# Feed-forward input weights as unsplit fp32 in four column tiles of the array

### What does this kernel compute?

```python
h = layer_norm(ALPHA * x + mix @ lw['w_o'], lw['ln1_w'], lw['ln1_b'])
ff_gate, ff_up = jnp.split(h @ lw['w_ffn_in'], 2, axis=-1)
y = layer_norm(ALPHA * h + (jax.nn.silu(ff_gate) * ff_up) @ lw['w_ffn_out'], lw['ln2_w'], lw['ln2_b'])
```

### What was edited?

The feed-forward input weights are no longer split, and neither is the stationary h. The weights are laid out in five pairs of a gate and an up chunk, 512 columns each, and a tail of 256 gate and 256 up columns. In a pair, h is padded from 72 to 96 rows and stands as three groups of 32; each fp32 matmul takes one group and 128 weight columns and writes one quarter of the partitions of the bank, so that four in a row use the four 32-column tiles of the array. The output of a chunk is 128x384 and is evicted and transposed in this form. The tail is multiplied in fp32 with all 72 rows and 512 columns in one matmul. The slabs of the output weights are split three slabs ahead, and their products and the rest of the kernel stay as they were.

```diff
-    chunks += [("o", KT // 2)] + [(f"ff{i}", 2) for i in range(NCH_FF)] + [("out", FT // 2)]
+    chunks += [("o", KT // 2)] + [(f"{x}{i}", 2) for i in range(NPAIR) for x in ("fg", "fu")] + [("ft", 2)] + [("out", FT // 2)]
...
+NATIVE = [name for name, _ in CHUNKS if name[0] == "f"]
+SPLIT = [u for name, _ in CHUNKS if name not in NATIVE for u in SLABS[name]]
...
-            steps += [step for step in (("split", u + 2), ("rest", u + 2)) if u + 2 < N_SLABS and step not in placed]
+            ahead = [v for v in (u + 2, u + 3) if v in SPLIT and v - u == (3 if v in SLABS["out"] else 2)]
+            steps += [(what, v) for v in ahead for what in ("split", "rest")]
...
+            def tiled(name, i, x):
+
+                u = SLABS[name][i]
+                raw_ready(pe, u)
+                bank, w = (take(name) if i == 0 else bank_of(name)), RAW[SLOT[u]]
+                for kt in range(4):
+                    k = 4 * i + kt
+                    for r in range(3):
+                        for q in range(4):
+                            s, g = (2 * r + q // 2, q % 2) if r < 2 else (q, 2)
+                            mm = pe.matmul(bank[32 * q:32 * q + 32, P * r:P * r + P], x[:, k, 32 * g:32 * g + 32],
+                                           w[:, kt, P * s:P * s + P], start=(k == 0 and r == 0), stop=(k == KT - 1),
+                                           skip_group_check=True)
+                if i == 0:
+                    mm.then_inc(slab_used, 1)
+                else:
+                    done(mm, name)
+
+            def tail(name, i, x):
...
+                for kt in range(4):
+                    k = 4 * i + kt
+                    mm = pe.matmul(bank[0:T, :], x[:, k, 0:T], w[:, kt, :], start=(k == 0), stop=(k == KT - 1),
+                                   skip_group_check=True)
...
@@ scalar
-                        act.activation(SG[i % 2][:], bank_of(name)[0:T, 0:256], ACT.Tanh, scale=0.5).then_inc(S["silu"], 1)
+                        act.activation(SG[i % 2][:], bank_of(name)[:, 0:384], ACT.Tanh, scale=0.5).then_inc(S["silu"], 1)
...
                     for i in range(2):
-                        halves([f"hT{i}"], [HH[:, 4 * i:4 * i + 4, :]], "hT_hi")
+                        full(act, f"hT{i}")
+                        free(copy(HT[:, 4 * i:4 * i + 4, 0:T], by_head(bank_of(f"hT{i}")[:, 0:4 * T])), f"hT{i}")
...
@@ vector
-                        free(dve.scalar_tensor_tensor(out=HID[i % 2][:], in0=g[:], scalar=0.5, in1=bank[0:T, 256:512],
+                        free(dve.scalar_tensor_tensor(out=HID[i % 2][:], in0=SG[i % 2][:], scalar=0.5,
+                                                      in1=bank_of(name)[:, 0:384], op0=ALU.mult, op1=ALU.mult), name)
```

More of the change, by code:

```diff
@@ L35 @@
 FT = FF // P
-NCH_FF = FF // 256
+NPAIR = FF // 512
+TP = 96
 LN_EPS, RMS_EPS = 1e-5, 1e-6
@@ L91 @@
     "up_hg1": [[("ev", "up_hg1")]],
[L92 to L105, removed]
+    "o": [[("ev", "gate_hg1"), ("mix", 1)], [], [], [("turn_keys",), ("states",), ("ev", "o"), ("ln1",)]],
+    "fg0": [[("new_states",)], [("ev", "fg0")]],
+    "fu0": [[], [("ev", "fu0")]],
+    "fg1": [[], [("ev", "fg1"), ("hid", 0)]],
+    "fu1": [[], [("ev", "fu1")]],
+    "fg2": [[], [("ev", "fg2"), ("hid", 1)]],
+    "fu2": [[], [("ev", "fu2")]],
+    "fg3": [[], [("ev", "fg3"), ("hid", 2)]],
+    "fu3": [[], [("ev", "fu3")]],
+    "fg4": [[], [("ev", "fg4"), ("hid", 3)]],
+    "fu4": [[], [("ev", "fu4")]],
+    "ft": [[("hid", 4)], [("ev", "ft")]],
+    "out": [[], [("hid", NPAIR)], [], [], [], [], [], [], [], [], [("ev", "out")]],
 }
@@ L112, in schedule @@
              ("ln_rows",), ("stats", "own")]
-    placed = [step for lists in AFTER.values() for after in lists for step in after]
     for name, n in CHUNKS:
         for i, u in enumerate(SLABS[name]):
-            steps += [step for step in (("split", u + 2), ("rest", u + 2)) if u + 2 < N_SLABS and step not in placed]
+            ahead = [v for v in (u + 2, u + 3) if v in SPLIT and v - u == (3 if v in SLABS["out"] else 2)]
+            steps += [(what, v) for v in ahead for what in ("split", "rest")]
             steps += [("mm", name, i)] + AFTER.get(name, [[]] * n)[i]
@@ L368, in build_layer @@
         HIDL = over("hidden_lo", [P, FT, T], F32R)
-        HH = over("h_hi", [P, KT, T], F32R)
-        HL = over("h_lo", [P, KT, T], F32R)
+        HT = over("h_T", [P, KT, TP])
         HR = over("h_rows", [T, D])
-        HID = [sb(f"hidden_rows{i}", [T, 256], F32, xs0 + 1024 * i) for i in range(2)]
-        SG = [sb(f"silu_rows{i}", [T, 256], F32, xs0 + 4096 + 1024 * i) for i in range(2)]
+        HID = [sb(f"hidden_rows{i}", [P, 384], F32, xs0 + 1536 * i) for i in range(2)]
+        SG = [sb(f"silu_rows{i}", [P, 384], F32, xs0 + 4096 + 1536 * i) for i in range(2)]
+        HIDT = sb("hidden_tail", [T, 256], F32, xs0 + 3072)
+        SGT = sb("silu_tail", [T, 256], F32, xs0 + 7168)
         assert at <= mix0
@@ L388, in build_layer @@
             "exp_done", "p_done", "o_hi", "o_lo", "qms_zero", "pair_done", "kd_done", "ho_sq", "ho_sum",
-            "ho_std", "ho_done", "hg_gate", "gate_used", "mix_done", "mix_hi", "mix_lo", "hT_hi",
-            "hT_lo", "silu", "hid_rows", "hid_hi", "hid_lo", "stored", "mem_stored", "y_stored", "new_state",
+            "ho_std", "ho_done", "hg_gate", "gate_used", "mix_done", "mix_hi", "mix_lo", "h_pad", "silu", "hid_rows", "hid_hi", "hid_lo", "stored", "mem_stored", "y_stored", "new_state",
             "h_norm", "rstd", "x_scaled", "state_tiles", "y_norm")}
@@ L423, in slab_done, with nth, hi_of @@
                 full(eng, what)
+        def nth(u):
+            return SPLIT.index(u)
+        def hi_of(u):
+            return WH[nth(u) % NHI]
         def raw_ready(eng, u):
@@ L437, in build_layer @@
         POOL_NORMS = (1, 3)
-        pool_slabs = [u for u in range(N_SLABS) if u not in DVE_ALONE]
+        pool_slabs = [u for u in SPLIT if u not in DVE_ALONE]
         def dve_tiles(u):
@@ L456, in split_ready @@
             def split_ready(u):
-                pe.wait_ge(w_hi, u + 1)
-                pe.wait_ge(w_lo, u + 1)
+                pe.wait_ge(w_hi, nth(u) + 1)
+                pe.wait_ge(w_lo, nth(u) + 1)
                 if u not in DVE_ALONE:
@@ L473, in rows_of @@
                     return (HIDH, HIDL) if name == "out" else (MIXH, MIXL)
-                return (HH, HL) if name[:2] == "ff" else (XOH, XOL)
+                return XOH, XOL
             def own(name, i):
@@ L479, in own @@
                 split_ready(u)
-                wh, wl = WH[u % NHI], WL[SLOT[u]]
+                wh, wl = hi_of(u), WL[SLOT[u]]
                 xh, xl = rows_of(name)
@@ L488, in own @@
                     pe.wait_ge(S["mix_lo"], i // 2 + 1)
-                elif name == "ff0":
-                    pe.wait_ge(S["hT_lo"], i + 1)
                 if name in ("o", "out"):
                     if name == "out":
-                        pe.wait_ge(S["hid_lo"], i + 1)
+                        pe.wait_ge(S["hid_lo"], i // 2 + 1)
                     end = 2 * len(slabs) - 1
@@ L522, in own, with ff @@
                     mm.then_inc(slab_used, 1)
+            def tiled(name, i, x):
[15 more added lines that the diff above has]
+            def tail(name, i, x):
+                u = SLABS[name][i]
+                raw_ready(pe, u)
+                bank, w = (take(name) if i == 0 else bank_of(name)), RAW[SLOT[u]]
+                for kt in range(4):
+                    k = 4 * i + kt
+                    mm = pe.matmul(bank[0:T, :], x[:, k, 0:T], w[:, kt, :], start=(k == 0), stop=(k == KT - 1),
+                                   skip_group_check=True)
+                if i == 0:
+                    mm.then_inc(slab_used, 1)
+                else:
+                    done(mm, name)
+            def ff(name, i):
+                if name == "fg0":
+                    pe.wait_ge(S["h_pad"], 1)
+                    freed(pe, f"hT{i}")
+                (tail if name == "ft" else tiled)(name, i, HT)
             def mem(name, i):
@@ L573, in _ @@
                 elif what == "mm":
-                    (mem if rest[0][:3] == "mem" else own)(*rest)
+                    (mem if rest[0][:3] == "mem" else ff if rest[0][0] == "f" else own)(*rest)
                 elif what == "xT":
@@ L594, in _ @@
                         u, cols = SLABS["hf"][k // 4], slice(P * h, P * h + P)
-                        mm = three(bank[:, 0:NPREV], WH[u % NHI][:, k % 4, cols], WL[SLOT[u]][:, k % 4, cols],
+                        mm = three(bank[:, 0:NPREV], hi_of(u)[:, k % 4, cols], WL[SLOT[u]][:, k % 4, cols],
                                    XPH[:, k, :], XPL[:, k, :], k == 0, k == KT - 1)
@@ L605, in _ @@
                         u = SLABS["hi"][k // 4]
-                        mm = three(bank[0:n, :], XPH[:, k, t0:t0 + n], XPL[:, k, t0:t0 + n], WH[u % NHI][:, k % 4, :],
```

(90 more changed lines are left out.)

### What does the profiler show before the change?

The page is one execution under the profiler, slowest core; times in us unless marked ns, Lnnn a source line. Parts: engine busy times, 40 slices in busy tenths (PEclk is TensorE's granted clock), DMA queues, the critical chain, the costliest instruction groups (busy, mean ns, idle before and its releaser), DMA issues.

```text
span 375.4 us, 4193 instructions; the slowest of 8 cores (360.4 to 375.4 us)
## 1 busy us (share of the span) xinstructions
PE 338.8 (90%) x1560; PEld 230.9 (62%) x1560; DVE 287.4 (77%) x278; ACT 187.1 (50%) x195; POOL 171.1 (46%) x126
## 2 busy tenths in 40 slices
PE   8985979979999999999991999889798999999992
PEld 3784847846897868875660765555555666665660
DVE  2479879997499990007790597999899999999976
ACT  2546185752421221234860237946574867868630
POOL 1243335965000000029999332626356566666980
PEclk9896888877888678888886699999999999999998
DMA  7997377687000092065799169999969999999701
GB/s 155 335 347 267 123 239 244 231 258 223 0 2 0 15 316 118 0 211 196 268 323 264 41 235 308 324 341 343 364 191 339 308 329 334 334 356 343 256 0 31
DMA packets 14155, 83.64 MB, mean 223 GB/s; under 512 B 1745, under 2 KB 2991, under 8 KB 5048
## 3 DMA queue, kind: packets, MB, share of 16 engines
q1 hardware_dynamic: 12920, 80.23, 64.4%
q0 software_dynamic: 784, 2.04, 2.0%
q10 hardware_dynamic: 432, 1.11, 1.3%
HBM read 82.36 MB, written 1.15 MB: 222 GB/s over the span
## 4 chain that ended last, share of the span: by engine, by line
PE 42%; DVE 28%; POOL 10%; issue 8%; DMA 6%; ACT 4%; SPq 0%; DVEq 0%; POOLq 0%; ACTq 0%
DVE w_lo L1220 14%; PE bank L464 11%; PE bank L465 11%; PE bank L466 11%; DMA w_raw<-in_weights 4%; POOL decay_out L918 3%; POOL decay_in L922 3%; ACT w_hi L939 2%; DMA prev_rows<-in_x_prev 2%; POOL decayed_q L906 2%; DVE hidden_rows L1438 1%; PE bank L749 1%; DVE prev_rows L1163 1%; POOL decayed_k L907 1%; DVE prev_rows L1168 1%
## 5 line engine op out<-in xcount | busy, mean ns | idle before, releaser
L1220 DVE TENSOR_TENSOR w_lo<-w_raw,w_hi 128x1536 fp32r<-128x1536 f32 (+2 forms) x72 | 165.0, 2324 | 39.5 <-ACT w_hi L939 38.2
L862 POOL TENSOR_TENSOR w_lo<-w_raw,w_hi 128x512 fp32r<-128x512 f32 x57 | 115.2, 2032 | 101.0 <-ACT w_hi L939 100.9
L939 ACT ACTIVATE w_hi<-w_raw 128x2048 fp32r<-128x2048 f32 (+1 forms) x73 | 135.0, 1886 | 18.2 <-DMA w_raw<-in_weights 11.1
L464 PE MATMUL bank<-w_hi,own_lo 128*72 128x512 f32 (+1 forms) x104 | 45.8, 440 | 4.6 <-issue 2.3
L465 PE MATMUL bank<-w_lo,own_hi 128*72 128x512 f32 (+1 forms) x104 | 45.1, 433 | 0.0
L466 PE MATMUL bank<-w_hi,own_hi 128*72 128x512 f32 (+1 forms) x104 | 44.8, 431 | 0.0
L464 PE MATMUL bank<-w_hi,h_lo 128*72 128x512 f32 x88 | 35.6, 405 | 1.9 <-issue 1.1
L466 PE MATMUL bank<-w_hi,h_hi 128*72 128x512 f32 x88 | 35.4, 402 | 0.0
L465 PE MATMUL bank<-w_lo,h_hi 128*72 128x512 f32 x88 | 35.4, 402 | 0.0
L896 POOL MEMSET decay_out<- 128x288 f32 x1 | 0.3, 337 | 76.3 <-PE bank L628 76.3
L464 PEld LDWEIGHTS bank<-w_hi,own_lo 128*72 128x72 f32 x104 | 17.2, 165 | 15.8 <-issue 8.3
(11 more groups left out here) (286 smaller groups left out, 605.3 us busy)
## 6 DMA issues: line engine op xcount, KB each, us to landing
w_raw<-in_weights SPq DMA_DIRECT2D x71, 1024.0 KB, 9.9
prev_rows<-in_x_prev SPq DMA_DIRECT2D x3, 512.0 KB, 18.2
mem_raw<-in_mem_T ACTq DMA_DIRECT2D x2, 512.0 KB, 8.1
w_raw<-in_weights SPq DMA_DIRECT2D x2, 512.0 KB, 9.8
ln_w_rows<-in_ln_w POOLq DMA_DIRECT2D x2, 288.0 KB, 5.6
ln_b_rows<-in_ln_b POOLq DMA_DIRECT2D x2, 288.0 KB, 6.2
sample_mem_kT<-in_mem_kT_s SPq DMA_DIRECT2D x1, 512.0 KB, 8.6
sample_mem_v<-in_mem_v_s SPq DMA_DIRECT2D x1, 512.0 KB, 10.2
```

The source lines that it names most:

```text
L464: pe.matmul(out, al, bh, start=start, stop=False, skip_group_check=True)
L862: pool.tensor_tensor(WL[SLOT[u]][:, k, :], RAW[SLOT[u]][:, k, :], f32(WH[u % NHI][:, k, :]), ALU.subtract).then_inc(w_lo_pool, 1)
L939: return act.activation(dst, src, ACT.Copy)
L1220: dve.tensor_tensor(WL[SLOT[u]][:, k, :], RAW[SLOT[u]][:, k, :], f32(WH[u % NHI][:, k, :]), ALU.subtract).then_inc(w_lo, 1)
```

### How long did it take before?

| what | before |
|---|---|
| time, median of 3 runs | 368.31 us (367.92 to 370.83) |
| profiled execution, span of the slowest core | 375.4 us (cores 360.4 to 375.4) |
| TensorE matmul busy | 338.8 us, 90% |
| VectorE busy | 287.4 us, 77% |
| ScalarE busy | 187.1 us, 50% |
| GpSimd busy | 171.1 us, 46% |
| weights and other reads | 82.36 MB, 222 GB/s over the span |

### What happened to the run time?

New time over old: 1.058, so slower.

The changed kernel takes 391.21 us (389.58 to 394.41), the kernel before 369.49 us beside it: a ratio of 1.058, with an interval of 1.052 to 1.063. It became 21.7 us slower. The profiled execution took 389.58 us; its spans are 377.6 to 387.5 us by core.

What follows compares the result with a forecast made beforehand. TensorE was taken to bound the feed-forward stage: 67 us tiled slabs, 8 tail and 2 transposes make 77 against 65, less 2 at the entry, so about 10 us longer: 378 us, range 362 to 392.

Steps and rivals of the forecast that it cites:

- The direction: Whole kernel: about 10 us longer; slower by over 1% given 0.60, within 1% 0.15, faster by over 1% 0.25.
- the prediction's own sum: Feed-forward stage on TensorE: 67 us tiled slabs, 8 tail, 2 transposes, 77 against 65, less 2 at the entry.
- The term of the tiled rounds: Feed-forward tiled slabs: 24 rounds of four tiles at 0.14 us, 3.4 us a slab, 67 us for twenty.
- The counter-case: Feed-forward stage: loads hide, a round costs 0.11 us, stage 53 + 10 us, split waits go, kernel ends near 363 us.
- The tail: End of the feed-forward input weights: 16 records of 512 columns at an estimated 0.5 us add 8 us.

### Why was the prediction wrong?

**The direction came out, but not for the reason given.** The prediction said that TensorE sets the end in this stage, and that taking the splits off ScalarE, VectorE and GpSimd would give little back. Both hold: the chain that ended last runs through TensorE's matmuls and the gaps between them, and before the change TensorE had been idle for only 2.5 of the 97 us from 260 to 357 us on core 6. The forecast was 378 us, 10 us more than before; measured were 391.21 us, 21.7 us more. But all of the 10 us came from a price for the tiled matmuls that was too high. With the price as measured, the prediction's own sum is 55.5 + 8 + 2 - 2 = 63.5 us against 65, a kernel about 2 us faster. So the direction was luck, and so was it that the measured time lies near the upper end of the forecast range and not beyond it.

**The main cause was no term of the sum.** The step that failed is that the sum counts only the array's work and puts the supply of instructions at nothing. TensorE ran out of instructions. The tile form needs 96 matmul records and 96 weight loads a slab, where the split form needed 12 of each. The array works off 256 instructions in 3.70 us, and in the changed kernel a block of them came only every 6.0 us on average, gaps included, because it moves beside the weight transfers (DMA share 0.74 to 1.07 in the gaps of core 0). TensorE therefore stood idle for 14.4 to 19.2 us on each core, in gaps of up to 4.7 us that stand 127 or 128 records apart or a multiple of that. On core 6 it lost about 5 us more where the granted clock had fallen behind a gap, to 0.50, the lower of its two levels (1.2 GHz). Three runs show it. With matmuls of 256 columns, so half the instructions in the same tiles, the gaps were 0.0 us and the kernel took 382.86 us, though the array was busy 8.7 us longer. With the same instructions and most of the weight transfers of the stage cut, 1323 records passed with one pause of 0.12 us, and gaps of up to 3.86 us came back with the transfers of the next stage. Without tiles there was no gap either, and the kernel took 378.74 us. Where a block waits on its way beside the weights no run shows.

The Trainium skill, "Runtime: NRT & Kernel Launch", section "Instruction fetch mechanics", says that instructions come in blocks of 16 KiB, 256 instructions, which the sequencer fetches by a DMA queue of its own. The trace agrees: gaps after 128 records with their loads, and 13 more packets for 0.21 MB and 3334 instructions more. The same section calls the cost of crossing such a block "mostly hidden"; here 14.4 to 19.2 us a core were not, and the measurement decides.

**The term of the tiled rounds was mis-sized.** The prediction took 0.14 us for a round of four tiles by 128 columns, from short bursts of tile matmuls elsewhere in the kernel, and so 3.4 us a slab and 67 us for twenty. In a long stream the round takes 0.116 us, a slab 2.8 us and twenty slabs 55.5 us. Most of the difference is the clock: the burst was read on core 0, where the granted clock was 0.81 at that moment. On core 6 of the same profile, at a granted clock of 1.00, the same eight records of 256 columns read:

```profile
101.45 0.64 PE L716 MATMUL bank<-sample_mem_kT,mx_q_sample 128*32 128x256 f32 x8
L716 PE MATMUL bank<-sample_mem_kT,mx_q_sample x8: 379/391/403, 101.4 to 101.7; 128*32 128x256 f32 x8
```

Read in the prediction's way, as the time from the first start to the last, that is 0.64 - 0.39 = 0.25 us for a round of 256 columns, so 0.125 us for 128 columns and 3.0 us a slab. What is left, 0.125 against 0.116, may be first weight loads that a stream hides; no run separates this.

A record of 72 rows by 512 columns takes 6.87 / 16 = 0.43 us untiled, so 128 columns of it 0.107 us, and four tiles side by side take 0.116: 3.7 times as many columns in the same time. The Trainium skill, "TensorEngine Tiling (Array Packing)", section "Theoretical Speedup", gives up to 4 times for a dimension of 32 or less; this trace agrees, with 3.7 in stretches without a gap and at full clock.

**The counter-case came true in its premise and not in its end.** Its premise was that the loads hide and a round costs 0.11 us; that would have led to 363 us. The round did cost 0.116 us, and at this speed the array emptied the supply of instructions. The two errors of the sum have opposite signs: about 12 us too much for the rounds, some 20 us missing for gaps and clock (14.4 + 6.2 us on core 6).

**The tail was about right.** Sixteen records of 512 columns were put at 8 us and took 3.58 + 3.43 = 7.0 us.

### What carries over to other kernels?

Beside the array time of a new matmul form, count its instructions: here a block of 256 came about every 6 us while weights kept the DMA engines busy, and small tiles ate it in 3.7. Matmuls with twice the columns and less of the array in use were faster (382.86 against 391.21 us), because they need half as many instructions. None of the three forms without splits beat the split one, 378.74 us without tiles being the best against 368.61. Idle time put down to "issue" at a fixed count of instructions, and not at the ends of buffers, is the sign to look for, together with the packets of the instruction queue. A duration read from a trace holds for the clock of its core at that moment: the same burst gave 0.14 us a round on a core at 0.81 and 0.125 us on one at 1.00.

### What did the hardware show that was not expected?

- The first gap came late: on cores 0 and 6 the first 309 records passed without one, and later 127 to 383 records between gaps. That would fit instructions in store when the stage begins; no run separates it.
- The clock does not follow every gap. On core 6 a gap of 2.32 us was followed by 127 records in 5.37 us, one of 1.85 us by 128 in 3.70, and a later one of 2.49 us also by 128 in 3.70.
- A short pause needs no loaded DMA engines: with the weight transfers cut, one of 0.58 us stands where their share was 0.00.
